# Down projections with the products of two output blocks alternating between two PSUM banks

### What is the reference?

```python
D_FF = 2752
def swiglu(x, w_in, w_out):
    hu = x @ w_in
    g, u = hu[..., :D_FF], hu[..., D_FF:]
    return (jax.nn.silu(g) * u) @ w_out

xp = xp + 0.5 * swiglu(rms_norm(xp, ffn1_norm[l]), ffn1_w_in[l], ffn1_w_out[l])
...  # projections, attention, merge
xp = xp + 0.5 * swiglu(rms_norm(xp, ffn2_norm[l]), ffn2_w_in[l], ffn2_w_out[l])
```

### Which lines change?

Both blocks of a pair are now worked on together: for every hidden block the three matmuls of output block a and the three of b are issued in turn, each to its own bank. TensorE waits for both units' weights before the first of these products, and both units are reported done at the end of the pair of units. The number and the operands of the matmuls, and the code of the other engines, are unchanged.

```diff
+            def both_columns(v, out_a, out_b, t, it):
+
+                pe.wait_ge(w_lo, v + 2 + LOOP_UNITS * it)
+                full = KB if t < 2 else FB - 1 - 2 * KB
+                for k in range(full):
+                    hi, lo = hhi[:, KB * t + k, :], hlo[:, KB * t + k, :]
+                    ha, hb = whi[:, v % NU, k, :], whi[:, (v + 1) % NU, k, :]
+                    first_block, last_block = t == 0 and k == 0, t < 2 and k == full - 1
+                    nc.tensor.matmul(out_a[:, 0:N], ha, hi, start=first_block, stop=False)
+                    nc.tensor.matmul(out_b[:, 0:N], hb, hi, start=first_block, stop=False)
+                    nc.tensor.matmul(out_a[:, 0:N], ha, lo, start=False, stop=False)
+                    nc.tensor.matmul(out_b[:, 0:N], hb, lo, start=False, stop=False)
+                    in_a = nc.tensor.matmul(out_a[:, 0:N], wlo[:, v % NU, k, :], hi, start=False, stop=False)
+                    in_b = nc.tensor.matmul(out_b[:, 0:N], wlo[:, (v + 1) % NU, k, :], hi, start=False, stop=False)
+                    if last_block:
+                        in_a.then_inc(unit_done, 1)
+                        in_b.then_inc(unit_done, 1)
+                if t == 2:
+                    tail_block(v, out_a)
+                    tail_block(v + 1, out_b)
+
             def down_turn(f, it, q0=0):
                 v = first[f"D{f}"] + 6 * q0
                 for q in range(2):
@@ -1275,12 +1296,7 @@
                     for t in range(3):
 
                         pe.wait_ge(h_lo, (f - 1) * FB + min(FB, KB * (t + 1)))
-                        for m in range(2):
-                            hidden = lambda k, t=t: (hhi[:, KB * t + k, :], hlo[:, KB * t + k, :], P)
-                            unit(v + 6 * q + 2 * t + m, ps[(6, 4)[q] + m], hidden, it, start=t == 0, stop=t == 2,
-                                 kl=range(KB if t < 2 else FB - 1 - 2 * KB), done=None if t < 2 else False)
-                            if t == 2:
-                                tail_block(v + 6 * q + 2 * t + m, ps[(6, 4)[q] + m])
+                        both_columns(v + 6 * q + 2 * t, ps[(6, 4)[q]], ps[(6, 4)[q] + 1], t, it)
```

### What did one profiled run look like?

The page is one execution under the profiler, slowest core; times in us unless marked ns, Lnnn a source line. Parts: engine busy times, 40 slices in busy tenths (PEclk is TensorE's granted clock), DMA queues, the critical chain, the costliest instruction groups (busy, mean ns, idle before and its releaser), DMA issues.

```text
span 634.5 us, 13053 instructions
## 1 busy us (share of the span) xinstructions
PE 625.1 (99%) x4804; PEld 606.8 (96%) x4804; DVE 417.7 (66%) x751; ACT 296.0 (47%) x480; POOL 137.1 (22%) x194
## 2 busy tenths in 40 slices
PE   8999999999999999999999999999999999999998
PEld 5899999999999999888889899999999999999998
DVE  5865666666555477599999849877666656574441
ACT  6653434344433345454544657454434343443330
POOL 1577775000011217564300000360000000000000
PEclk9999999999999999999999999999999999999999
DMA  8767676545545545743232314535555554555530
GB/s 322 267 225 232 213 228 209 175 147 164 193 147 169 194 150 178 225 135 110 86 130 71 133 69 167 170 130 172 159 166 166 161 170 161 162 157 197 170 107 20
DMA packets 34907, 104.79 MB, mean 165 GB/s; under 512 B 6064, under 2 KB 8752, under 8 KB 34864
## 3 DMA queue, kind: packets, MB, share of 16 engines
q1 hardware_dynamic: 30432, 97.98, 46.3%
q0 software_dynamic: 3616, 4.73, 2.7%
q10 hardware_dynamic: 816, 1.51, 0.7%
HBM read 100.21 MB, written 1.70 MB: 161 GB/s over the span
## 4 chain that ended last, share of the span: by engine, by line
PE 83%; DVE 8%; DMA 2%; SPq 2%; ACT 2%; issue 1%; POOL 1%; ACTq 0%; POOLq 0%
PE ps L1206 27%; PE ps L1208 26%; PE ps L1207 26%; DVE wlo L855 2%; SPq L488 1%; DMA x<-in_x 1%; DVE acc L1040 1%; DVE probs L1055 1%; DVE probs L1020 1%; DVE acc L995 1%; PE ps L1332 1%; PE ps L1394 1%; PE ps L1404 1%; DVE best L991 1%; DVE tmp L1121 1%
## 5 line engine op out<-in xcount | busy, mean ns | idle before, releaser
L855 DVE TENSOR_TENSOR wlo<-raw,whi 128x1024 fp32r<-128x1024 f32 (+2 forms) x180 | 217.6, 1213 | 118.7 <-ACT whi L618 118.4
L1206 PE MATMUL ps<-nhi,whi 128*128 128x288 f32 (+1 forms) x944 | 283.2, 300 | 1.3 <-DVE kv L1109 0.7
L1207 PE MATMUL ps<-nlo,whi 128*128 128x288 f32 (+1 forms) x944 | 278.5, 295 | 0.0
L1208 PE MATMUL ps<-nhi,wlo 128*128 128x288 f32 (+1 forms) x944 | 277.6, 294 | 0.0
L618 ACT ACTIVATE whi<-raw 128x1024 fp32r<-128x1024 f32 (+2 forms) x180 | 181.1, 1029 | 122.2 <-PE ps L1208 109.5
L1206 PEld LDWEIGHTS ps<-nhi,whi 128*128 128x128 f32 (+1 forms) x944 | 176.6, 187 | 6.2 <-issue 3.0
L1208 PEld LDWEIGHTS ps<-nhi,wlo 128*128 128x128 f32 (+1 forms) x944 | 177.3, 188 | 0.0
L1207 PEld LDWEIGHTS ps<-nlo,whi 128*128 128x128 f32 (+1 forms) x944 | 176.9, 187 | 0.3
L1206 PE MATMUL ps<-hhi,whi 128*128 128x288 f32 x336 | 99.5, 296 | 0.0
L1207 PE MATMUL ps<-hlo,whi 128*128 128x288 f32 x336 | 99.1, 295 | 0.0
L1208 PE MATMUL ps<-hhi,wlo 128*128 128x288 f32 x336 | 98.8, 294 | 0.0
(11 more groups left out here) (188 smaller groups left out, 673.9 us busy)
## 6 DMA issues: line engine op xcount, KB each, us to landing
raw<-in_weights SPq DMA_DIRECT2D x164, 512.0 KB, 3.4
raw<-in_weights SPq DMA_DIRECT2D x16, 384.0 KB, 3.5
raw<-in_weights SPq DMA_DIRECT2D x4, 256.0 KB, 6.1
kt<-in_cache_kidx_a POOLq DMA_DIRECT2D x32, 32.0 KB, 2.9
kt<-in_cache_k_b POOLq DMA_DIRECT2D x16, 64.0 KB, 3.2
kt<-in_cache_k_a POOLq DMA_DIRECT2D x32, 32.0 KB, 3.0
vb_pg<-in_cache_v_b POOLq DMA_DIRECT2D x16, 64.0 KB, 3.1
cst<-in_constants ACTq DMA_DIRECT2D x1, 948.0 KB, 8.1
```

The source lines that it names most:

```text
L855: nc.vector.tensor_tensor(wlo[:, v % NU, 0:nk, 0:w], raw[:, v % NR, 0:nk, 0:w], whi[:, v % NU, 0:nk, 0:w].bitcast(F32), ALU.subtract).then ...
L1206: nc.tensor.matmul(out[0:w, 0:N], h, hi, start=start and i == 0, stop=False)
L1207: nc.tensor.matmul(out[0:w, 0:N], h, lo, start=False, stop=False)
L1208: ins = nc.tensor.matmul(out[0:w, 0:N], l, hi, start=False, stop=stop and done is not False and i == len(ks) - 1)
```

### How long did it take before?

| | |
|---|---|
| time, median of 3 runs | 635.64 us (634.34 to 635.65) |
| span of the profiled execution | 634.5 us |
| TensorE matmul, busy | 625.1 us, 99% |
| VectorE, busy | 417.7 us, 66% |
| ScalarE, busy | 296.0 us, 47% |
| GpSimd, busy | 137.1 us, 22% |
| granted TensorE clock, every fortieth of the span | 0.9 of full speed or more |

### What happened to the run time?

New time over old: 1.0077, so slower.

The changed kernel took 640.45 us (638.99 to 641.38, 6 runs) where the kernel before took 635.6 us (634.34 to 635.85, 6 runs): a ratio of 1.0077, 95% interval 1.0066 to 1.0089, so 4.85 us slower. The profiled execution has a span of 639.2 us, 4.7 us above the one before.

The account below looks back on a forecast made before the run. The prediction took the kernel to be bound by TensorE where the change acts; stalls of 1.8 and 1.8 us plus 0.2 us at the end made 3.8 us on 635.6, so 639.4 us, range 636.2 to 641.8.

Parts of the forecast that it names:

- That alternating neither costs TensorE anything nor gives anything back: Down stages: products already start every 0.13 us without a gap at bank switches, so the 1,040 products keep their time.
- Three stalls of 0.6 us: First down stage, three turns: a 7.0 us chain from the pair's end against 6.4 us of products, 1.8 us in all.
- A stall of 1.8 us at the projections: End of first down stage: nlo of block 6 needed after 2.4 us, there about 4.2 us after the pair's end.
- The sum behind the forecast: Time from the pair's end to nlo of block 6, about 3.4 + 0.4 + 0.5 = 4.2 us.
- That the second down stage's splits fit: Second down stage: it has no normalization, so the weight splits fit and no stall was forecast.
- 0.2 us at the end: Kernel's end: the last two evacuations no longer overlap products, 0.46 - 0.27 = 0.2 us.
- The strongest way to the other side: Down stages: successive accumulation into one bank costs; a tenth of 0.13 us returned, 13.9 us, gives 625.5 us; faster: chance 0.08.

### Why was the prediction right?

The direction and the cause were right, and the measured 640.45 us lay in the forecast range of 636.2 to 641.8 us; the loss forecast as 3.8 us was 4.85 us.

The main cause of the outcome: with the products of two output blocks taken in turn, the first block of a pair is done 0.27 us ahead of the pair's end instead of 2.27 us, and with it its buffers come free that much later. Behind that point in the first down stage VectorE and ScalarE have one long sequence in program order: evacuation, normalization of `nhi`, split, evacuation, normalizations, split. It takes 7.0 us and TensorE has 6.4 us of work for it. With the products put back into the old order, and the wait for both units and the late reports kept, the kernel took 639.96 us and had the same stalls. With only that wait added to the kernel before it took 635.25 us, ratio 1.0006. With the alternation kept and the sequence reordered (both evacuations, all normalizations, both splits, 6.0 us) it took 634.63 and 634.87 us in two runs, ratios 0.9998 and 0.9997. Together they isolate the late release.

Point by point:

- That alternating neither costs TensorE anything nor gives anything back: right but for 0.3 us a stage. With the change in the second down stage alone the kernel took 635.26 us, ratio 0.9998. The 520 products of that stage go from first to last in 68.90 us where they took 69.20 us.
- Three stalls of 0.6 us where TensorE waits for the next split weights, 1.8 us in all: right, a little small. The first evacuations of successive pairs in the first down stage lie 17.94, 18.09 and 18.09 us apart in the changed kernel, and 17.34 us before: 2.1 us. The first down stage went from 69.20 us (148.66 to 217.86) to 71.25 us (147.53 to 218.78).
- A stall of 1.8 us at the projections, which need the low part of block 6 of the normalized input after 18 products: it measured 2.05 us from start to start, 1.8 us as a wait of the profile. The sum behind the forecast, from the first evacuation to the end of block 6's `nlo`, holds to the digit: 202.45 + 0.51 - 198.72 = 4.24 us before (its rounded terms, 3.4 + 0.4 + 0.5, were added up as 4.2) and 222.70 + 0.51 - 218.97 = 4.24 us in the changed kernel. The row of that `nlo` in the kernel before:

```profile
202.45 0.51 DVE L882 SCALAR_TENSOR_TENSOR nlo<-x,gains,nhi  x1
```

- That the second down stage's splits fit: right, no wait there.
- 0.2 us at the end, where the last evacuations no longer overlap products: from the start of the last product to the end of the span 639.2 - 635.97 = 3.23 us against 634.5 - 631.53 = 2.97 us, 0.26 us. The 0.3 us that alternating gives back in that stage cancel it.
- Left out of the sum: the granted clock. In the profiled execution it fell behind the 2 us stall, with means of 0.85 and 0.72 over the two stretches of 4 us from 222 us on, a mix of the two levels, 2.4 and 1.2 GHz; it cost about 1.7 us.

The terms measured at full clock are 2.05 (first down stage) + 2.05 (projections) - 0.3 + 0.26 = 4.06 us. Executions with a mean granted clock of 0.999 or more averaged 638.87 us (2 of the changed kernel) and 634.83 us (44 of the kernel before): 4.04 us apart. The other 10 of the changed kernel averaged 640.66 us, and the others of the kernel before (25) 635.71 us. So about 4.0 us are the stalls. The rest, 0.8 us by the medians and 1.2 us by the means of all these executions, goes with the lower clock: the changed kernel falls to it more often, 10 times of 12 against 25 of 69, and is 1.8 us slower when it does, against 0.9 us. With 14 spare products where TensorE had stalled at the projections, which take about as long as the stall, the kernel took 639.08 and 639.65 us, the second 1.1 us under the changed kernel run beside it; the profiles show the clock at 1.00 where it had fallen. The Trainium skill, in "TensorE: Matmul & The Clock Gate", section "What's actually happening", has it that the array is throttled by default and that activity releases it. The traces agree with the part on activity, with 0.72 behind the stall and 1.00 in the same stretch with the stall filled. What decides whether a given stall brings the clock down stays open: a kernel with the same 1.8 us wait (the change in the first down stage alone) kept 1.00 behind it in its profile.

The strongest way to the other side, a cost of successive accumulation into one bank that alternating would return (a tenth of 0.13 us on each of 1,040 products, 13.9 us), was refuted: the spacing went from 69.20 / 519 = 0.1333 us to 68.90 / 519 = 0.1328 us.

### What carries over to other kernels?

Interleaving two accumulations delays the first one's completion to the end of both. Where other engines release buffers, evacuate or normalize on that event, lay out their work from the pair's end in program order, and compare its sum with what TensorE has left to do: here 7.0 us against 6.4 us. Putting both evacuations and the normalizations ahead of both splits brought it to 6.0 us and repaired all of it. A stall is also to be priced with the clock behind it: the 2.05 us stall cost about 3.8 us in the profiled execution.

### What did the runs show of the hardware?

Taking the products of two output blocks in turn, each into its own bank, spared about 0.6 ns a product. The first and last products of the second down stage, in the kernel before and in the changed kernel (timeline of TensorE):

```profile
562.33 0.30 PE L1206 MATMUL ps<-hhi,whi 128*128 128x288 f32 x1
...
631.53 0.29 PE L1216 MATMUL ps<-hhi,wlo 128*128 128x288 f32 x1
```

```profile
567.07 0.30 PE L1279 MATMUL ps<-hhi,whi 128*128 128x288 f32 x1
...
635.97 0.29 PE L1216 MATMUL ps<-hhi,wlo 128*128 128x288 f32 x1
```

That is 69.20 and 68.90 us for 520 products; with the old product order and the changed kernel's waits and reports it was 69.15 us (566.59 to 635.74), so it is the order and not the smaller number of waits. With 864 more products of the second gate and up stages alternating, the stretch from their first product to the kernel's last shrank from 232.57 to 232.10 us, 0.5 ns a product. Which part of TensorE this comes from was not found out; the order of the banks and that of the weights changed together.

The stall of a wait is longer than the bracket of the profile: 1.79 us there, 2.05 us from start to start, because the bracket begins at the modelled end of the product before (221.47 us, where the next start was due at 221.31) and the first spacing behind the wait was 0.24 us in place of 0.13 us.

TensorE's granted clock fell to 1.2 GHz behind a stall of about 2 us at the start of the projections, in four of five profiles with such a stall and in none of nine without it. In the profile of the changed kernel it did not fall in the stall but behind it: products started again at 223.26 us, 0.13 us apart from 223.50 on, and 0.24 us apart from 224.83 on. At that level the products started every 0.24 us in place of 0.133 us, and one such fall cost about 1.7 us.
